# Moving the squares, the statistics and the scales of the next unit's first norm inside a two-layer hybrid decoder step

## The diff under test

`LATE` holds units 0 to 4, all units that have a next one. Only unit 0 had the following order before; now all five have it. ScalarE does all six of its squares of the next n1 after the last gate step (before: three after gate step 6 and three after gate step 7). VectorE does its two squares after `x_out` of out tile 1 (before: after the merge of gate step 6). TensorE runs the statistics after out tile 3 (before: after out tile 1). VectorE's scales stand two after `x_out` 5, three after `x_out` 6 and three ahead of `x_out` 7 (before: two each after `x_out` 4 and 5 and two each ahead of `x_out` 6 and 7). No instruction is added or removed.

```diff
+LATE = (0, 1, 2, 3, 4)
@@ pe_order and the TensorE tail (the same edit in both)
-            if m == (1 if v else 3) and v + 1 < NU:
+            if m == (3 if v in LATE else 1) and v + 1 < NU:
@@ ScalarE tail
-                if m >= 6 and v + 1 < NU and v > 0:
+                if m >= 6 and v + 1 < NU and v not in LATE:
                     for i in range(3):
                         square("n1", v + 1, 3 * (m - 6) + i)
-            if v == 0:
+            if v in LATE:
                 for i in range(6):
-                    square("n1", 1, i)
+                    square("n1", v + 1, i)
             if v + 1 < NU:
                 root("n1", v + 1)
@@ VectorE tail
-                if v + 1 < NU and m == 6 and v > 0:
+                if v + 1 < NU and m == 6 and v not in LATE:
                     square("n1", v + 1, 6)
                     square("n1", v + 1, 7)
             for m in range(KT):
-                if v + 1 < NU and m >= 6 and v > 0:
+                if v + 1 < NU and m >= 6 and v not in LATE:
                     scale("n1", v + 1, 2 * (m - 4))
                     scale("n1", v + 1, 2 * (m - 4) + 1)
+                if v in LATE and m == 7:
+                    for i in range(5, 8):
+                        scale("n1", v + 1, i)
                 x_out(v, m)
-                if v == 0 and m == 1:
-                    square("n1", 1, 6)
-                    square("n1", 1, 7)
-                if v + 1 < NU and m in (4, 5) and v > 0:
+                if v in LATE and m == 1:
+                    square("n1", v + 1, 6)
+                    square("n1", v + 1, 7)
+                if v + 1 < NU and m in (4, 5) and v not in LATE:
                     scale("n1", v + 1, 2 * (m - 4))
                     scale("n1", v + 1, 2 * (m - 4) + 1)
-                if v == 0 and m >= 5:
-                    for i in range((0, 2, 5)[m - 5], (2, 5, 8)[m - 5]):
-                        scale("n1", 1, i)
+                if v in LATE and m in (5, 6):
+                    for i in range((0, 2)[m - 5], (2, 5)[m - 5]):
+                        scale("n1", v + 1, i)
                 if m >= 6:
                     square("n2", v, m)
```

## The program it belongs to

```python
def rmsnorm(x, g):
    y = x * rsqrt(mean(x * x, axis=-1) + 1e-6)
    return y * g

for l in range(2):
    h = rmsnorm(x, norm1_g[l])                       # "n1"
    proj = h @ w_in[l]                               # u_pool | u_ssm | two gates
    y_pool = pool_mixer(u_pool, ...)                 # branch A
    y_ssm = glu_out(ssm_mixer(u_ssm, ...), w_glu[l]) # branch B
    x = x + (sigmoid(g_pool) * y_pool + sigmoid(g_ssm) * y_ssm) @ w_out[l]
    h2 = rmsnorm(x, norm2_g[l])                      # "n2"
    up = h2 @ w_up[l]
    x = x + (gelu(causal_conv3(up[:, :2816])) * up[:, 2816:]) @ w_down[l]
y = rmsnorm(x, norm_f_g)                             # "f"
```

## Where the time went without the edit

| what | value |
|---|---|
| time, median of 3 runs | 1749.79 us (1749.01 to 1750.22) |
| profiled execution | 1749.58 us |
| its span on the slowest core | 1747.9 us (1742.4 to 1747.9 over the cores) |
| TensorE matmuls busy | 1640.2 us, 94% |
| VectorE busy | 1102.4 us, 63% |
| ScalarE busy | 576.0 us, 33% |
| chain that ended last | PE 78%, DVE 11%, DMA 5%, issue 3%, ACT 3% |
| squares on ScalarE (L986) | 90 of them, 66.2 us, 778 ns each |
| mean granted TensorE clock on the slowest core | 0.98 |

### Profiler output for the unedited kernel

The page is one execution under the profiler, slowest core; times in us unless marked ns, Lnnn a source line. Parts: engine busy times, 40 slices in busy tenths (PEclk is TensorE's granted clock), DMA queues, the critical chain, the costliest instruction groups (busy, mean ns, idle before and its releaser), DMA issues.

```text
span 1747.9 us, 31358 instructions; the slowest of 8 cores (1742.4 to 1747.9 us)
## 1 busy us (share of the span) xinstructions
PE 1640.2 (94%) x11609; PEld 1060.0 (61%) x11616; DVE 1102.4 (63%) x1567; ACT 576.0 (33%) x758; POOL 183.0 (10%) x350
## 2 busy tenths in 40 slices
PE   4949999999999999999999999999899999989996
PEld 2625666666666665566666666666566666655664
DVE  6876688344688588568744568734558855556633
ACT  4713333114333225543302433312333321323321
POOL 1001011110011110001011001111001111001110
PEclk9969999999999999999999999999999999999998
DMA  8818666996666797475699476676857678745663
GB/s 173 143 17 161 111 106 105 170 196 105 111 118 106 135 196 161 73 119 103 102 184 205 79 120 106 109 136 104 206 95 125 107 121 145 156 73 98 109 114 101
DMA packets 123251, 218.75 MB, mean 125 GB/s; under 512 B 64288, under 2 KB 64928, under 8 KB 123040
## 3 DMA queue, kind: packets, MB, share of 16 engines
q0 software_dynamic: 49824, 167.79, 57.5%
q1 hardware_dynamic: 70256, 47.15, 10.5%
q10 hardware_dynamic: 3024, 1.81, 0.4%
HBM read 357.36 MB, written 19.41 MB: 216 GB/s over the span
## 4 chain that ended last, share of the span: by engine, by line
PE 78%; DVE 11%; DMA 5%; issue 3%; ACT 3%; DVEq 0%; SPq 0%; ACTq 0%; POOL 0%; POOLq 0%
PE pm L880 16%; PE pm L904 15%; PE pm L885 15%; PE pm L746 10%; PE pm L762 5%; PE pm L693 5%; PE pm L809 3%; PE pside L667 2%; PE pm L682 2%; PE pm L797 2%; DVE cb L1188 1%; DVE T L1185 1%; ACT Toep L959 1%; DVE h L1188 1%; DVE sc L1185 1%
## 5 line engine op out<-in xcount | busy, mean ns | idle before, releaser
L880 PE MATMUL pm<-h,wr 128*128 128x346 bf16 (+1 forms) x2080 | 332.1, 311 | 5.1 <-DVE a_ff L1185 5.1
L885 PE MATMUL pm<-h,wr 128*128 128x344 bf16 (+1 forms) x2080 | 328.7, 310 | 0.0
L1188 DVE SCALAR_TENSOR_TENSOR cb<-pm,vecs,cb 128x688 f32<-128x688 f32 (+1 forms) x264 | 247.7, 938 | 103.5 <-ACT cb L1145 64.0
L904 PE MATMUL pm<-a_ff,wr 128*128 128x344 bf16 (+1 forms) x2112 | 311.7, 310 | 0.5 <-DMA wr<-down_tiles 0.5
L904 PEld LDWEIGHTS pm<-a_ff,wr 128*128 128x128 bf16 x2112 | 206.2, 98 | 104.3 <-issue 0.8
L880 PEld LDWEIGHTS pm<-h,wr 128*128 128x128 bf16 x2080 | 198.3, 97 | 115.4 <-issue 10.2
L885 PEld LDWEIGHTS pm<-h,wr 128*128 128x128 bf16 x2080 | 201.9, 97 | 106.5
L746 PE MATMUL pm<-h,wr 128*128 128x344 bf16 (+1 forms) x1536 | 243.1, 312 | 6.0 <-ACT tz L1070 2.5
L1161 ACT ACTIVATE cb<-cb 128x688 f32<-128x688 f32 (+1 forms) x132 | 103.2, 782 | 309.4 <-DVE cb L1188 309.3
L746 PEld LDWEIGHTS pm<-h,wr 128*128 128x128 bf16 x1536 | 150.2, 98 | 86.8 <-issue 9.4
L1145 ACT ACTIVATE cb<-pm,vecs 128x688 f32<-128x688 f32 (+1 forms) x132 | 122.3, 927 | 109.1 <-PE pm L880 93.3
(11 more groups left out here) (179 smaller groups left out, 1438.9 us busy)
## 6 DMA issues: line engine op xcount, KB each, us to landing
wr<-up_tiles POOLq DMA_DIRECT2D x132, 512.0 KB, 5.3
wr<-down_tiles POOLq DMA_DIRECT2D x66, 512.0 KB, 7.1
wr<-gate_tiles POOLq DMA_DIRECT2D x48, 512.0 KB, 7.5
wr<-u_tiles POOLq DMA_DIRECT2D x24, 512.0 KB, 5.2
wG<-glu_tiles POOLq DMA_DIRECT2D x48, 256.0 KB, 10.9
wr<-out_tiles POOLq DMA_DIRECT2D x24, 512.0 KB, 5.8
scrx<-X SPq DMA_DIRECT2D x16, 344.0 KB, 13.4
X<-scrx SPq DMA_DIRECT2D x16, 344.0 KB, 21.2
```

The source lines that it names most:

```text
L880: ins = e.matmul(p_g[:, hi, 0:n + 2], lhsT=wt[:, k, 0:128], rhs=h2[:, k, hi * n:hi * n + n + 2], start=k == 0, stop=k == KT - 1)
L885: ins = e.matmul(p_v[:, hi, 0:n], lhsT=wt[:, k, 128:256], rhs=h2[:, k, 2 + hi * n:2 + hi * n + n], start=k == 0, stop=k == KT - 1)
L904: ins = e.matmul(pt[:, hi, 0:n], lhsT=wt[:, f % 16, :], rhs=a_ff[:, k, hi * n:hi * n + n], start=k == 0, stop=k == FT - 1)
L1188: return e.scalar_tensor_tensor(out=out, in0=a, scalar=s, in1=c, op0=op0, op1=op1)
```

## Measured

The kernel needs nearly the same time, 0.35% less.

The changed kernel takes 1744.34 us (median) against 1750.02 us for the kernel before, measured side by side; the ratio is 0.9965 with a 95% interval of 0.9952 to 0.9978, so it is faster by 0.35%, about 6 us. In the profiled executions the mean over the eight cores of the time from first to last instruction fell from 1744.7 to 1738.7 us.

What follows compares the result with a forecast made beforehand. TensorE was taken to bound the tails, so only its waits count. The terms -7.2 - 1.0 + 4.4 + 1.5 + 3.0 = +0.7 us gave no change that counts, 1750.5 us, range 1746 to 1755 us.

Steps and rivals of the forecast that it cites:

- The heads: Head tiles after units 1 to 4: each loses 0.75 us under unit 0's order, taken as the new one; 3.0 us more.
- Unit 4: Last merge before the out tiles: VectorE's squares no longer wait for X ahead of it; 5.3 + 1.9 = 7.2 us less.
- Unit 2's last gate step: A table copy no longer stands behind three squares; some 1 us of TensorE's wait for it goes, an estimate.
- Unit 2's new stall: Out tile 5 waits for the buffer freed by the last Toep copy: 4.4 us, plus about 1.5 us of fallen clock.
- The clock term: Unit 2's out stage: the clock should fall again after the wait ahead of out tile 5, about 1.5 us more.
- The way to slower: Unit 4's X wait only moves, returning half its gain; unit 2's stall lowers the clock longer: 1755 us; slower 0.27.
- The way to faster: The heads after units 1 to 4 lose less and unit 2's clock holds: 1746 us; chance of faster 0.17.

## Afterwards

### Why the prediction was wrong

**What made the kernel faster** is unit 4. There VectorE, which works in order, had to square the last two tiles of the next unit's X before it merged gate step 7, and these tiles were still on their way from memory: it waited 7.15 us on the slowest core, and TensorE 3.1 to 7.4 us over the cores (5.7 us on the mean core), ahead of the first out tile; the first 32 matmuls behind that wait ran on a lowered clock, 6.8 instead of 4.8 us. With the squares behind out tile 1 that wait is gone on seven cores, and on the eighth it is 2.9 us at a later place. The gate, out and head stages of unit 4 became 8.7 us shorter on the mean core. With those two squares alone put back in unit 4, the changed kernel took 1756.8 us and lost the whole gain and more; with ScalarE's six squares put back the same stages stayed within 0.3 us in sum. So VectorE's squares are the main cause; ScalarE's account for little, at most the 0.9 us that TensorE waited behind them on the mean core before and the 0.4 us of slow clock in that gate stage. The Trainium skill says in PSUM — Partial Sum Buffer, section "Engine vs sequencer instructions", that the queues of ScalarE and VectorE are strictly first in, first out. The trace agrees: the last input of the merge's first instruction was there 7.3 us before it started, and it started only when the squares ahead of it had finished.

The forecast was no change, 1750.5 us, and the kernel took 1744.3 us. Of these 6.2 us the heads, read wrongly, make about 4.2 us; unit 4 gave 1.5 us more than forecast, and unit 2 cost 0.7 us less (0.2 us too many in sum, less than the stages that the change doesn't touch vary). Point by point:

- **The heads, forecast as a loss of 3.0 us: this step failed.** It compared the head after unit 0 with the one after unit 3, found 0.75 us more, and took unit 0's order to be the new one. It was not: in unit 0 the last three scales stood behind the last addition, and the change puts them ahead of it. The 0.75 us per unit was thus the price of the order that the change abolishes. Measured, the head after unit 0 became 0.8 us shorter, and units 1 and 3 each gained 0.2 us over out stage and head together (TensorE no longer waits about 1 us for the buffer of out tile 6, but the head holds the late scales, 0.9 us). With the last three scales put back behind the last addition in all five units, every head was 0.7 to 0.8 us longer, and half of the gain was gone from the mean span (3.0 of 6.0 us; ratio to the kernel before 0.9995, 0.9982 to 1.0008). Had the forecast read this right, its sum would have been lower by 3.0 us, by 0.8 us for unit 0 and by 0.4 us for units 1 and 3: 1746.3 us.
- **Unit 4, forecast as 7.2 us, gave 8.7 us.** The mechanism and the place were right. The size came from the slowest core, with 5.3 us of wait and 1.9 us of slow clock. On the mean core of the kernel before, that wait was 0.4 us longer (5.7 us) and the slow clock behind it cost 0.1 us more; TensorE waited another 0.9 us for the tanh of gate step 7 behind ScalarE's squares (0 to 2.3 us by the core), and a lowered clock within the gate stage cost 0.4 us. All that went, and with it the 0.2 us that units 1 and 3 gained too. Against it stand 0.5 us on the mean core for the one core whose wait only moved. That X would have landed by out tile 1 held on seven cores of eight.
- **Unit 2's last gate step, forecast as 1 us, gave 2.1 us.** The wait itself fell by 0.7 to 0.85 us, about as forecast; the term left out the clock. Behind the wait of 2.59 us the 16 gate matmuls had taken 3.69 us on the slowest core, and behind 1.74 us they took 2.55 us. The clock had fallen there on seven cores; on the eighth the same wait of 2.59 us left them at 2.55 us.
- **Unit 2's new stall, forecast as 4.4 + 1.5 us, was 4.24 us and 2.6 us of slow clock.** The Toep copy of 4.7 us stood behind the root on ScalarE, the root behind the late statistics, and out tile 5 needed the copy's buffer. With the copy alone moved ahead of the root the out stage fell from 28.6 to 21.9 us and the kernel to 1738.5 us: the idle time and the slow matmuls behind it went together. The clock term was 1.1 us too small on the slowest core. The out stage as a whole grew by only 5.6 us, since without the stall the new order is 1.2 us shorter there than the old one (21.9 against 23.0 us), which the forecast left out.
- **The way to slower, that unit 4's wait for X would only move,** came true on one core of eight, for 2.9 of its former 4.8 us of idle time; its out stage took 25.5 us against 21.1 us on the other seven.
- **The way to faster, 1746 us, had the heads lose less and unit 2's clock hold.** The heads did lose less, they even gained; the clock did not hold. The time came close to this figure by the first of the two alone.

Unit by unit the measured sum is -0.8 - 0.2 + 4.2 - 0.2 - 8.7 = -5.7 us on the mean core, of -6.0 us in all. The change in units 0 and 4 alone, without the stall in unit 2, took the mean span down by 10.4 us (ratio 0.9933).

The Trainium skill, TensorE: Matmul & The Clock Gate, section "What's actually happening", gives TensorE's clock two states, a throttled one at 1.2 GHz and a full one at 2.4 GHz, set by how busy the engine has been. The trace agrees: behind the stall of 4.24 us the granted clock was 0.50 and 48 matmuls took 9.89 instead of 7.32 us.

### What to carry to other kernels

An instruction that waits for a load belongs behind the work that TensorE needs next, on an engine that works in order: two squares of under 2 us cost about 8 us on the mean core (5.7 us of TensorE's wait and 2.0 us of slow matmuls) because a merge stood behind them. When the statistics or another source of a chain is moved later, look at everything that stands behind its consumer on that engine; a copy that frees a PSUM buffer and depends on none of it goes ahead. And when one unit is taken as the example of a new order, compare its instruction order with the new code line by line, down to whether three scales stand ahead of an addition or behind it.

### What the runs showed of the hardware

- Idle times of TensorE can cost more than their length, and the length alone doesn't tell how much. In unit 2, 1.74 us of idle time left the next 16 matmuls at 2.55 us on all cores; 2.44 to 2.59 us made them 3.69 to 4.23 us on seven cores, and on the eighth 2.59 us left them at 2.55 us. The same 4.24 us ahead of 48 matmuls made them 9.00 us on two cores and 9.86 to 10.02 us on the other six, instead of 7.32 us. Ahead of unit 4's first out tiles 3.13 and 6.74 us both left 32 matmuls at 6.22 us, and 7.37 us at 7.73 us.
- The same X loads of unit 4 (352 KB each) had a median time to landing of 14.3 to 20.4 us depending on core and kernel, though no kernel changed them. A wait for such a load differs by core: TensorE's was 3.1 to 7.4 us in the kernel before and 5.1 to 12.4 us with VectorE's squares put back into the changed one.
